# A hybrid sparse attention layer: x scaled on ScalarE, and blocks selected ahead of the index sums

## What was changed

In the first loop the product of x and the reciprocal of its root mean square is computed by ScalarE (`scale_x`) instead of VectorE. In tiles 5 to 14 `select` is one run ahead of the index sums, after `residual` and `global_factors`, as in the other tiles; it writes to parts of `SC` instead of in place, and the eviction of `cmp` no longer waits for it. The `idx` pieces begin with the `dsa` steps and no longer three steps earlier; `nsT` comes at the eighth `dsa` step at the latest; the fronts and the outputs are spread up to the window steps of the next tile instead of the end of `sel`.

```diff
-    apart_ = i_ >= SELECT_BETWEEN and nxt_
-    if not apart_:
-        put(d0 - 1 if i_ == 0 else d0 + max(0, min(7, n_ - 3)), "nsT", i_, 0, 1)
+    put(d0 - 1 if i_ == 0 else d0 + max(0, min(7, n_ - 3)), "nsT", i_, 0, 1)
...
-        lead_ = 3 if i_ > SELECT_BETWEEN else 0
         for k_ in range(2 * nchunks(i_ + 1)):
-            at_ = min(d0 - lead_ + k_, last_)
+            at_ = min(d0 + k_, last_)
             put(at_, "idx", i_ + 1, k_ // 2, k_ % 2)
-    if not apart_:
-        at_ = max(at_, s0 - 4)
-    at_ = min(at_, last_)
-    end_ = END["win", i_ + 1] - 2 if nxt_ and not apart_ else END["sel", i_] - 2
+    at_ = min(max(at_, s0 - 4), last_)
+    end_ = END["win", i_ + 1] - 2 if nxt_ else END["sel", i_] - 2
...
-    if apart_:
-        first_.append(("nsT", i_, 0, 1))
...
+            def scale_x(t):
+                k = t % 2
+                e.wait_ge(v_rx, t + 1)
+                act(xn_a[k][:], xt_a[t % 3][:], AF.Copy, scale=st_a[k][:, 2:3]).then_inc(a_xn1, 1)
...
                 read_keys(t)
+                if t + 2 < NT:
+                    scale_x(t + 2)
                 read_values(t)
...
-                        if kind == "cmp":
-                            e.wait_ge(v_nsel, 2 * i)
...
             def rms(t):
-                k = t % 2
                 e.wait_ge(a_rms, t + 1)
-                e.reciprocal(out=st_a[k][:, 2:3], in_=st_a[k][:, 1:2]).then_inc(v_ord, done.tick())
-                e.wait_ge(v_ord, done.n)
-                ts(xn_a[k][:], xt_a[t % 3][:], st_a[k][:, 2:3], None, ALU.mult).then_inc(v_xn1, 1)
+                e.reciprocal(out=st_a[t % 2][:, 2:3], in_=st_a[t % 2][:, 1:2]).then_inc(v_rx, 1)
...
-                between = i >= SELECT_BETWEEN and i + 1 < NQ
-                if not between:
-                    if i >= 1:
-                        global_factors(i - 1)
-                    for part in range(5):
-                        select(i, part)
-                    local_factors(i)
+                if i >= 1:
+                    global_factors(i - 1)
+                select(i)
+                local_factors(i)
                 if i + 1 < NQ:
-                    chunks = nchunks(i + 1)
-                    for ch in range(chunks):
-                        index_scores(i + 1, ch)
-                        if between:
-                            if ch == 0:
-                                global_factors(i - 1)
-                            for part in range(5):
-                                if part * (chunks - 1) // 6 == ch:
-                                    select(i, part)
-                            if 5 * (chunks - 1) // 6 == ch:
-                                local_factors(i)
-                    mask_scores(i + 1)
+                    index_scores(i + 1)
```

More of the change, by code:

```diff
@@ L73 @@
 MIX_APART = 2
-SELECT_BETWEEN = 5
 TANH_FROM = 7
@@ L351, in build @@
             big = junk8[:].bitcast(F32)
+            impn = SC[:, 0:512].rearrange("p (h j) -> p h j", j=64)
+            imp2 = SC[:, 512:640].rearrange("p (g j) -> p g j", j=64)
             gm, gm2 = big[:, 512:768], big[:, 768:1024]
@@ L393, in build @@
         a_rms = sem("a_rms")
+        a_xn1 = sem("a_xn1")
         a_hT1 = sem("a_hT1")
@@ L409, in build @@
         v_wK = sem("v_wK")
-        v_xn1 = sem("v_xn1")
+        v_rx = sem("v_rx")
         v_kss = sem("v_kss")
@@ L513, in load_x @@
                 if t >= 3:
-                    e.wait_ge(v_xn1, t - 2)
+                    e.wait_ge(a_xn1, t - 2)
                     e.wait_ge(d_x[t % 3], 16 * (t // 3))
@@ L585, in store @@
                 e.dma_start(out=y[i * 128:(i + 1) * 128, :], in_=xr[:]).then_inc(d_y, 16)
-            e.wait_ge(v_xn1, NT)
+            e.wait_ge(a_xn1, NT)
             e.wait_ge(a_sq, NT)
@@ L632, in x_transpose @@
             def x_transpose(t):
-                e.wait_ge(v_xn1, t + 1)
+                e.wait_ge(a_xn1, t + 1)
                 if t >= 1:
@@ L946, in _ @@
             rms(0)
+            scale_x(0)
             rms(1)
             copy_hT(0)
+            scale_x(1)
             rms(2)
@@ L1246, in gate_z, with index_scores @@
                 stt(Zs[j % 3][:], zt, 1.0, xt[:], ALU.add, ALU.mult).then_inc(v_z, 1)
[L1248 to L1262, removed]
-                n = nkeys(j)
+            def index_scores(j):
+                n = nkeys(j)
+                for ch in range(nchunks(j)):
+                    w = min(512, n - ch * 512)
+                    scs = SC[:, ch * 512:ch * 512 + w]
+                    for h in range(4):
+                        m = PAIR[j, ch, h // 2]
+                        rr = RR[m % 2][:, h % 2, 0:w]
+                        e.wait_ge(a_F, READ["idx", j, ch, h // 2])
+                        if h == 0:
+                            ts(scs, rr, wi[j % 2][:, 0:1], None, ALU.mult).then_inc(v_R, 1)
+                        else:
+                            e.wait_ge(v_R, 2 * m + h % 2)
+                            stt(scs, rr, wi[j % 2][:, h:h + 1], scs, ALU.mult, ALU.add).then_inc(v_R, 1)
                 e.wait_ge(v_R, 2 * (PAIR[j, nchunks(j) - 1, 1] + 1))
@@ L1319, in mask_keys, with select @@
                 ts(negd[:, 0:n], SC[:, 0:n], thr[:, 3:4], NEGM, ALU.is_lt, ALU.mult).then_inc(v_negd, 1)
-            def select(i, part):
+            def select(i):
                 oc = OH["cmp"][0][:, :, 64:128]
-                if part == 0:
-                    e.wait_ge(a_ev, CALL["cmp", i] + 1)
-                    e.wait_ge(v_ord, done.n)
-                    if i >= 1:
[L1328 to L1361, removed]
@@ new lines, in select @@
+                e.wait_ge(a_ev, CALL["cmp", i] + 1)
+                e.wait_ge(v_ord, done.n)
+                if i >= 1:
+                    e.wait_ge(v_negd, i + 1)
+                    e.wait_ge(v_cA, i)
+                    e.wait_ge(v_nsel, 2 * i)
+                red(sm[:, 0:8], oc).then_inc(v_ord, done.tick())
+                e.wait_ge(v_ord, done.n)
+                ts(sm[:, 0:8], sm[:, 0:8], 1e-30, None, ALU.max).then_inc(v_ord, done.tick())
+                e.wait_ge(v_ord, done.n)
@@ new lines, in select @@
+                e.reciprocal(out=sm[:, 8:16], in_=sm[:, 0:8]).then_inc(v_ord, done.tick())
+                e.wait_ge(v_ord, done.n)
+                tt(impn, oc, sm[:, 8:16].unsqueeze(2).to_broadcast([128, 8, 64]), ALU.mult).then_inc(v_ord, done.tick())
+                e.wait_ge(v_ord, done.n)
+                red(imp[:], impn.rearrange("p (g r) j -> p g j r", g=2)).then_inc(v_ord, done.tick())
+                e.wait_ge(v_ord, done.n)
+                e.wait_ge(d_tab, 16 * (i + 1))
+                tt(imp[:], imp[:], tab[:].unsqueeze(1).to_broadcast([128, 2, 64]), ALU.add).then_inc(v_ord, done.tick())
@@ new lines, in select @@
+                e.wait_ge(v_ord, done.n)
+                for g in range(2):
+                    e.max(out=m8[:, g, 0:8], in_=imp[:, g, :]).then_inc(v_ord, done.tick())
+                for g in range(2):
+                    e.wait_ge(v_ord, done.n - 1)
+                    e.match_replace(out=imp2[:, g, :], in_to_replace=m8[:, g, 0:8], in_values=imp[:, g, :],
+                                    imm_value=-3.0e38).then_inc(v_ord, done.tick())
+                for g in range(2):
+                    e.wait_ge(v_ord, done.n - 1)
+                    e.max(out=m8[:, g, 8:16], in_=imp2[:, g, :]).then_inc(v_ord, done.tick())
@@ L1363, in local_factors @@
+                if i >= 1:
+                    e.wait_ge(p_F, JOB["nsT", i - 1, 0] + 1)
+                for g in range(2):
+                    e.wait_ge(v_ord, done.n - 1 + g)
+                    ts(nsel[:, g, :], imp[:, g, :], m8[:, g, 15:16], NEGM, ALU.is_lt, ALU.mult).then_inc(v_nsel, 1)
             def local_factors(i):
@@ L1399, in _ @@
                     residual(i - 2)
-                between = i >= SELECT_BETWEEN and i + 1 < NQ
-                if not between:
-                    if i >= 1:
-                        global_factors(i - 1)
-                    for part in range(5):
-                        select(i, part)
-                    local_factors(i)
-                if i + 1 < NQ:
-                    chunks = nchunks(i + 1)
-                    for ch in range(chunks):
-                        index_scores(i + 1, ch)
-                        if between:
-                            if ch == 0:
-                                global_factors(i - 1)
-                            for part in range(5):
-                                if part * (chunks - 1) // 6 == ch:
-                                    select(i, part)
-                            if 5 * (chunks - 1) // 6 == ch:
-                                local_factors(i)
-                    mask_scores(i + 1)
+                if i >= 1:
+                    global_factors(i - 1)
+                select(i)
+                local_factors(i)
+                if i + 1 < NQ:
+                    index_scores(i + 1)
                     bracket(i + 1)
```

## What the kernel has to compute

```python
h = rms_norm(x, norm_gain)
proj = h @ w_in                                  # queries, keys, values, gates, indexer
o_cmp, p_cmp = compressed_branch(qn, kc_cmp, vc_cmp)
sel_idx = selection_indices(p_cmp)               # top 16 blocks of 64 keys, per query
o_sel = selected_branch(qn, ks_r, vs, sel_idx)
o_win = window_branch(qn, kw_r, vw)              # the last 512 keys
o_nsa = (g0 * o_cmp + g1 * o_sel + g2 * o_win) * silu(z_n)
score = sum_h relu(qi_h @ ki.T) * wi_h           # indexer, 4 heads
o_dsa = attention over the 256 keys of highest score, * silu(z_d)
y = x + concat(o_nsa, o_dsa) @ w_out
```

## Baseline

| what | us |
|---|---|
| time, median of 3 runs | 1628.14 (1612.38 to 1641.24) |
| profiled execution: time / span | 1611.91 / 1610.4 |
| TensorE busy | 1222.0 (76%) |
| VectorE busy | 1162.9 (72%) |
| ScalarE busy | 1091.1 (68%) |
| GpSimd busy | 739.5 (46%) |
| VectorE idle ahead of the first sum of a chunk, waiting for ScalarE | 73.2 |
| the wait ahead of the sums in tile 14 | 11.06 |
| stretch 36 to 263 us (the projection of the keys): VectorE / ScalarE busy | 171.47 / 120.72 |
| stretch 480 to 1000 us: TensorE / VectorE / ScalarE busy | 418.63 / 420.36 / 384.21 |
| stretch 1000 to 1560 us: TensorE / VectorE / ScalarE busy | 456.04 / 425.32 / 437.21 |

### One profiled run, no edit

How to read it: one execution, slowest core, us unless ns; L and a number is a source line. 1 busy time by engine, 2 the same in 40 slices (tenths; PEclk the granted TensorE clock), 3 DMA queues, 4 the chain that set the end, 5 groups by cost and what they waited for, 6 DMA issues and landing times.

```text
span 1610.4 us, 36311 instructions; the slowest of 8 cores (1605.3 to 1610.4 us)
## 1 busy us (share of the span) xinstructions
PE 1222.0 (76%) x10973; PEld 617.4 (38%) x11124; DVE 1162.9 (72%) x1927; ACT 1091.1 (68%) x1402; POOL 739.5 (46%) x854
## 2 busy tenths in 40 slices
PE   2676766766788787787878787887878878879886
PEld 1444544422333333333433333433334333334442
DVE  3777775268767778887979697868969689689400
ACT  2555553456656767677686878778797796788874
POOL 2568864778674575471726171704417035020201
PEclk9989997877877999789999999999999899899998
DMA  7555644200101100101010001010000100000001
GB/s 225 147 167 158 173 141 133 86 22 7 51 7 43 45 16 18 44 3 45 13 34 16 30 2 44 2 44 2 16 30 2 44 2 2 29 2 2 28 2 40
DMA packets 37608, 77.08 MB, mean 48 GB/s; under 512 B 6832, under 2 KB 16048, under 8 KB 37168
## 3 DMA queue, kind: packets, MB, share of 16 engines
q1 hardware_dynamic: 37424, 74.75, 15.6%
HBM read 66.34 MB, written 8.39 MB: 46 GB/s over the span
## 4 chain that ended last, share of the span: by engine, by line
PE 37%; DVE 17%; ACT 16%; issue 15%; POOL 8%; DMA 4%; DVEq 1%; SPq 1%; ACTq 0%; POOLq 0%; another core or an unknown queue 0%
PE p_pp L626 18%; ACT s_ET L902 11%; PE p_ff L626 11%; PE p_oo L626 7%; DVE s_SC L1115 4%; DVE s_junk L1306 3%; DMA s_wst<-wQ 3%; POOL s_ktmp2a L1460 2%; ACT s_junk L902 2%; POOL s_ktmpb L1481 1%; PE p_ff L629 1%; POOL s_wQb L1453 1%; DMA s_xta<-x_all 1%; DVE s_kbufa L1107 1%; DVE s_krota L1107 1%
## 5 line engine op out<-in xcount | busy, mean ns | idle before, releaser
L902 ACT ACTIVATE s_ET<-p_pp 128x1024 bf16<-128x1024 f32 x644 | 650.3, 1025 | 145.7 <-PE p_oo L626 142.2
L1306 DVE TENSOR_SCALAR_CACHE_REDUCE s_junk<-s_SC,s_thr 128x512 uint8<-128x512 f32 (+14 forms) x165 | 429.6, 2604 | 18.2 <-DVE s_thr L1107 0.5
L626 PEld LDWEIGHTS p_oo<-s_Vaug,s_ET 128*128 128x128 bf16 x4960 | 227.5, 101 | 176.8 <-issue 104.3
L626 PE MATMUL p_oo<-s_Vaug,s_ET 128*128 128x65 bf16 x4960 | 271.0, 200 | 12.8 <-ACT s_OcmpA L902 10.4
L1115 DVE SCALAR_TENSOR_TENSOR s_SC<-s_junk,s_wi,s_SC 128x512 f32<-128x512 bf16 (+1 forms) x213 | 162.0, 761 | 43.6 <-ACT s_junk L902 24.0
L626 PE MATMUL p_pp<-s_QnT,s_KT 64*128 64x512 bf16 x696 | 147.1, 416 | 59.2 <-ACT s_ET L902 54.8
L1481 POOL TENSOR_TENSOR s_OselA<-s_OselA,s_cfB 128x512 f32<-128x512 f32 x16 | 17.1, 1071 | 364.5 <-DVE s_cfB L1107 139.8
L626 PE MATMUL p_pp<-s_i,s_negd 128*128 128x512 bf16 x483 | 159.2, 402 | 9.8 <-issue 9.2
L902 ACT ACTIVATE s_junk<-p_ff 128x1024 bf16<-128x1024 f32 (+1 forms) x142 | 139.6, 983 | 39.3 <-PE p_ff L626 22.5
L626 PE MATMUL p_pp<-s_QdT,s_KT 64*128 64x512 bf16 x544 | 112.1, 402 | 70.2 <-ACT s_ET L902 63.8
L626 PE MATMUL p_ff<-s_wQb,s_xhb 128*128 128x512 bf16 (+1 forms) x598 | 147.0, 378 | 20.9 <-ACT s_xhb L902 13.5
(11 more groups left out here) (180 smaller groups left out, 2087.2 us busy)
## 6 DMA issues: line engine op xcount, KB each, us to landing
s_xta<-x_all SPq DMA_DIRECT2D x32, 512.0 KB, 4.2
s_wst<-wQ SPq DMA_DIRECT2D x32, 291.5 KB, 4.1
s_wst<-w SPq DMA_DIRECT2D x32, 256.0 KB, 3.6
s_xt<-x_own SPq DMA_DIRECT2D x16, 512.0 KB, 3.8
s_xr<-x_own SPq DMA_DIRECT2D x16, 512.0 KB, 3.6
y<-s_xr SPq DMA_DIRECT2D x16, 512.0 KB, 2.7
s_wst<-wO SPq DMA_DIRECT2D x16, 256.0 KB, 3.1
s_csa<-cs_all SPq DMA_DIRECT2D x32, 64.0 KB, 1.8
```

The lines of the kernel that those rows point to most:

```text
L626: return e.matmul(out, lhsT=lhsT, rhs=rhs, start=start, stop=stop, skip_group_check=True)
L902: return e.activation(out=out, in_=in_, func=func, **kw)
L1306: e.tensor_scalar(out=junk8[:, 0:n], in0=SC[:, 0:n], scalar1=thr[:, 0:1], scalar2=None, op0=ALU.is_ge, op1=ALU.add, accum_out=thr[:, 1:2]) ...
```

## Measured

Change in run time: -0.63%.

| | before | after |
|---|---|---|
| time, median of 14 runs each, us | 1615.51 | 1602.50 |
| lowest to highest | 1611.05 to 1641.24 | 1601.08 to 1618.98 |
| ratio to before (95% interval) | | 0.9937 (0.9922 to 0.9951) |
| span of the profiled execution, us | 1610.4 | 1601.0 |
| VectorE / ScalarE / GpSimd busy, us | 1162.9 / 1091.1 / 739.5 | 1141.4 / 1120.0 / 724.7 |

By the ratio the kernel became 0.6% faster. The 1628.14 us in the table of before was the median of three runs, some of them disturbed; the ratio uses undisturbed runs alone.

What follows compares the result with a forecast made beforehand. It took the VectorE-GpSimd exchange to set the key projection and, conditionally, VectorE to hold tiles 5 to 9. Its terms, -12.8 + 15 + 5, gave about 7 us more; forecast 1632 us, between 1605 and 1658.

Steps and rivals of the forecast that it cites:

- VectorE's own time was not on the path, but the overlap with GpSimd was: Key projection: scaling off VectorE shortens GpSimd's second multiplication from 1.16 to 0.72 us, 12.8 us over 29 tiles.
- the select ahead of the sums makes a middle tile's chain on VectorE longer: Tile 8, done as in tile 4: 10.97 + 18.6 = 29.6 us against 26.6, 3.0 us more.
- tiles 5 to 9 lose 15 us by it and the late tiles 5: Selection ahead of sums: middle tiles 5 to 9 lose 15 us; late tiles estimated at 1 us each, 5 us.
- The condition: Middle tiles 5 to 9: the 15 us loss applies if VectorE holds these tiles.
- The sum: Whole kernel: -12.8 + 15 + 5, about 7 us more, or half a per cent.
- the late tiles have idle time on VectorE: Late tiles: VectorE has more idle time there, so the loss is estimated at only 1 us each.
- The base: Starting time for the whole kernel, not stated in the prediction, which gives about 7 us more and 1632 us.
- the counter-case: Whole kernel: VectorE's idle time hides the delay, fronts fill light window steps, only the projection's gain stays; about 1612 us.
- the term of tiles 5 to 14: New order in tiles 5 to 14: 15 us lost in the middle tiles plus 5 in the late ones.
- The strongest way against it: Whole kernel: idle VectorE hides the whole delay, fronts fill light window steps, only the projection's gain stays; about 1612 us.

## Afterwards

### Why the prediction was wrong

The main cause of the measured 0.6% is the scaling of x. VectorE's product ran beside GpSimd's second multiplication of the key rotation and held it up: its median was 1172 ns with the product beside it and 721 ns without, and VectorE, which carries the key loop, waits for GpSimd in nearly every one of the 32 tiles. With the scaling moved alone the kernel took 0.9943 of the time before (0.9922 to 0.9964), against 0.9937 for the whole change; with VectorE made to compute the product as well, unused, it took 1.0012 and the multiplication 1.17 us. The new order of tiles 5 to 14 added nothing to it that can be told. The way in which one engine holds up the other is seen in the timeline of before. GpSimd's multiplication started at 243.72 us, and VectorE's product stands there as

```profile
243.36 0.95 DVE L1111 TENSOR_SCALAR s_xna<-s_xta,s_st1a 128x1024 bf16<-128x1024 f32 x1
```

So the product ran until 244.31; the multiplication ended at 244.88, 0.57 us after it. Of its usual 0.72 us it had done at most about 0.15 in the 0.59 us beside the product.

The Trainium skill, in "SBUF — State Buffer", section "SBUF: two separate sides", says that VectorE, when it runs in a mode that uses two ports or has two inputs in SBUF, and GpSimd take one shared pair of ports as an exclusive lock, on which the loser blocks until the other's instruction is done. The trace agrees in the effect: 0.57 of the usual 0.72 us were left when the product ended. That the product runs in such a mode is not shown by any run here.

Point by point:

- *That VectorE's own time was not on the path, but the overlap with GpSimd was, 0.44 us in each of 29 tiles, 12.8 us.* Right in mechanism and size: 0.45 us by the medians in 28 tiles, and the first mask came 12.6 us earlier (median over eight cores).
- *That the select ahead of the sums makes a middle tile's chain on VectorE longer, 29.6 against 26.6 us in tile 8.* Nearly right for that tile, partly by luck: 28.8 us measured on the core shown, and over the eight cores about 4 us more than before, where 3.0 were forecast. But the residual, VectorE's addition behind the mask, did not wait for the outputs there as it does in tile 4; it followed the mask at once, so the sums started 7.63 us after the mask and not 10.97. They then took 21.14 us and not 18.6, because VectorE waited between them for ScalarE, 5.7 us in all.
- *That tiles 5 to 9 lose 15 us by it and the late tiles 5.* This is the step that failed. The 15 us were the 3.0 of tile 8 taken five times, on the condition that VectorE holds these tiles; the other 5 had no row behind them. The condition did not hold: in the kernel before, the masks of tiles 6 to 14 were ready 1.9 to 10.7 us ahead of their use (medians over the cores), 1.9 to 7.9 in tiles 6 to 9. And tile 8 did not stand for the others: VectorE's way from the mask to the end of the sums grew by 4.4 us in tiles 5 to 9 together and became 6.1 us shorter in tiles 10 to 14. In time, against the kernel with the scaling alone, tiles 5 to 9 took 4.8 us less and tiles 10 to 14 took 7.9 us less (3 to 8 in other kernels with the same order). The sum priced only VectorE's chain. It left out what the move of the index pieces and fronts does to the steps on TensorE and ScalarE: in tiles 6 to 14 the `dsa` stage fell from 398.1 to 368.8 us, while `sel` rose from 331.0 to 344.0 and the window stage, with the waits for the masks, from 106.8 to 118.3. Part of it only moves from one tile to the next: tile 5 fell by 7.9 us and tile 6 rose by 4.5.
- *That the late tiles have idle time on VectorE.* They have, but not ahead of the last tile. The wait of 11.06 us ahead of the sums in tile 14 lies behind the mask of tile 14. The next mask, that of tile 15, was only 1.55 us early in the kernel before. So tile 15, which the prediction did not price at all, paid: 101.2 us, against 90.7 with the scaling alone. The last mask itself came no later (1488.7 against 1489.5 us): TensorE had become faster, VectorE had not, and the lead was lost in waiting. With two search passes left out in four tiles, tile 15 fell back to 91.6 us and the kernel to 0.9863 of the time before; the same cut with the old order and the scaling alone gave 0.9918, which the intervals do not tell from its 0.9943.
- *The base.* The sum gives 7 us more, and on the 1628.14 us of the table of before that would be 1635, not 1632. The forecast of 1632 and the 1612 named for the counter-case both fit a base of about 1625, which is stated nowhere. Over more runs the kernel before takes 1615.51. Of the 29.5 us between forecast and result about 9 are this base, and the other 20 are the term of tiles 5 to 14. Measured, the new order of these tiles, with x scaled on VectorE as before, cost 0.36% (0.10 to 0.61), which is 6 us; on top of the scaling it cost nothing that can be told.
- *The strongest way against it, that only the gain of the projection stays,* came true, though for the reason given only in part: the masks had been early, which left room for a delay of VectorE in the middle tiles, but TensorE's wait for masks rose from 5.1 to 29.4 us, and the shorter `dsa` stage made up for that.

What stays open is which of the moves (the selection ahead of the sums, no lead of the index pieces, later fronts, another place for the transposition of the selection) relieves the `dsa` steps; none was run by itself. In tile 5 it is not the lead: the index pieces had none there before, and its `dsa` stage still fell from 31.0 to 26.5 us.

### What to carry to other kernels

An instruction that hides in a wait can still be what makes the wait long: look at what the awaited engine does in a tile where the hidden instruction is missing. Moving it to ScalarE paid here though VectorE was waiting, not full. When work is moved between two engines that both nearly set the pace, price both, and look at the last tile by itself: its slack is not that of the tiles before it. A loss read in one tile is not the loss of each tile: read the same stretch in all of them before multiplying. And measure progress by the engine that sets the end, not by when a helper delivers.

The Trainium skill, in "Perfetto Trace Analysis", section "Optimizing Scalar/DVE Operations", names a saturated VectorE as the ground for moving work to ScalarE. This case has another: in the loop VectorE waited 27.9 us for GpSimd before and 46.4 us after, and the move paid by what it freed on GpSimd.

### What the runs showed of the hardware

That a multiplication of 0.72 us by itself takes 1.16 us beside a product was seen before the change; that an unneeded product brings all of it back was not shown there. With one unneeded product put back on VectorE, the kernel gave back all of its 0.6%. ScalarE takes longer for the same product than VectorE did (1.15 against 0.95 us), and no wait for x grew by it: TensorE waited 5.7 us in all for x in the key loop before and 4.8 us after.

GpSimd's first multiplication of each pair is of the same shape as the second and still takes 1.18 us in the kernel after (1.18 before). VectorE's own multiplication of the rotation runs beside it, from 230.45 until 231.14 us in the timeline after; GpSimd's runs from 230.54 until 231.72, so it too ends 0.58 us after VectorE's instruction. If it could be brought to 0.72 us like the second, 0.46 us in each of 32 tiles, about 14 us, would be at stake; that is an estimate from these rows, and no run tried it.
